# Expert loop: gate and up in chunk pairs of 1024 columns, rows fetched and returned by 0/1 permutations in split matmuls

## The diff under test

MSEQ now has pairs: GG and UU are two chunks, whose weights come as four halves of 256 rows x 1024 columns, and the seventh chunk stays single. C comes after the first gate pair, ahead of the up products. The return matrix is 0/1; the gate weight of each slot is gathered by a small matmul (slot_gates) and multiplied into the product of gate and up. X and C multiply F32R operands, hi and lo parts of y2 (split once) and of the down result (split in each job by ScalarE and VectorE). The final gain is loaded to another place.

```diff
+        for cp in range(NPR):
+            MSEQ.append(("GG", cp))
+            if cp == 0:
                 MSEQ += [("C", i) for i in range(2 * LT)]
+            else:
+                MSEQ += [("T", 2 * cp - 2), ("T", 2 * cp - 1)]
+            MSEQ.append(("UU", cp))
+            if cp == 1:
                 MSEQ.append(("P", 0))
+            if cp:
+                MSEQ += [("D", 2 * cp - 2), ("D", 2 * cp - 1)]
+        MSEQ += [("G", FC - 1), ("T", FC - 3), ("T", FC - 2), ("U", FC - 1), ("D", FC - 3), ("X", 0), ("X", 1),
+                 ("T", FC - 1), ("D", FC - 2), ("D", FC - 1)]
...
+                        elif len(kind) == 2:
+                            src = w[2 * P * half:2 * P * half + 2 * P, 2 * N * cc:2 * N * cc + 2 * N]
...
+            nc.scalar.activation(y2_hi[:, :, :], y2, ACT.Copy).then_inc(y2hi_ready, 1)
...
-                    nc.scalar.activation(ye[:, hf * N:hf * N + N], PS[:, 6 + hf, :], ACT.Copy).then_inc(ye_ready, 1)
+                    nc.scalar.activation(ye_hi[:, hf * N:hf * N + N], PS[:, 6 + hf, :], ACT.Copy).then_inc(yehi_ready, 1)
...
+            def slot_gates(j):
+                nc.vector.tensor_copy(gcur.unsqueeze(2), gatej[:, :, bass.ds(j, 1)]).then_inc(gcur_ready, 1)
...
+            def rest_down(j):
+                for hf in range(2):
+                    dve.wait_ge(yehi_ready, hf + 1 + 2 * j)
+                    nc.vector.tensor_tensor(ye_lo[:, hf * N:hf * N + N], PS[:, 6 + hf, :],
+                                            ye_hi[:, hf * N:hf * N + N].bitcast(F32), ALU.subtract).then_inc(ye_ready, 1)
+
+            def take_gates(j):
+                dve.wait_ge(gslot_full, j + 1)
+                nc.vector.tensor_copy(gslot, PS[:, 5, 0:1]).then_inc(gslot_ready, 1)
...
-                        nc.vector.tensor_tensor(hm[:, cc % 2, :], sgm[:, cc % 2, :], mv_bank(it), ALU.mult).then_inc(mv_free, 1)
+                    nc.vector.scalar_tensor_tensor(out=hm[:, cc % 2, :], in0=sgm[:, cc % 2, :], scalar=gslot, in1=mv_bank(it),
+                                                   op0=ALU.mult, op1=ALU.mult).then_inc(mv_free, 1)
...
+                    if split:
+                        pairs = [(part[:, tt, k * P:k * P + P], perm[:, tt, :]) for tt in range(LT) for part in (y2_hi, y2_lo)]
+                    else:
+                        pairs = [(y2[:, tt, k * P:k * P + P], perm[:, tt, :].bitcast(F32)) for tt in range(LT)]
+                    last = accumulate(bank[:, k4 * P:k4 * P + P], pairs)
                 last.then_inc(ma_full, 1)
 
+            def slot_gates(j):
+
+                pe.wait_ge(gcur_ready, j + 1)
+                accumulate(PS[:, 5, 0:1], [(perm[:, tt, :].bitcast(F32), gcur[:, tt:tt + 1]) for tt in range(LT)])\
+                    .then_inc(gslot_full, 1)
...
-                nc.tensor.matmul(bank, permT[:, cc // 2 * P:cc // 2 * P + P], ye[:, hf * N:hf * N + N],
-                                 start=True, stop=True).then_inc(mv_full, 1)
+                pick, h_ = permT[:, cc // 2 * P:cc // 2 * P + P], slice(cc % 2 * N, cc % 2 * N + N)
+                ins = nc.tensor.matmul(bank, pick, ye_hi[:, h_], start=True, stop=False)
+                if frees:
+                    ins.then_inc(moe_free, 1)
+                nc.tensor.matmul(bank, pick, ye_lo[:, h_], start=False, stop=True).then_inc(mv_full, 1)
...
+                            order = [(k, h_) for k in range(nk) for h_ in range(len(parts))]
+                            if final:
+                                order = [(k, h_) for h_ in range(len(parts)) for k in range(nk)]
+                            for n2, (k, h_) in enumerate(order):
+                                kk, c_ = nk * half + k, slice(h_ * N, h_ * N + N)
+                                last = three_of(banks[h_], xe_hi[:, kk, :], xe_lo[:, kk, :], hi[:, k, c_], lo[:, k, c_],
+                                                kk == 0, kk == KD - 1, frees and half == 0 and n2 == 0)
...
+                        if cc == 0:
+                            pe.wait_ge(y2lo_ready, 1)
+                            pe.wait_ge(perm_ready, 2 * LT + LT * j)
+                            slot_gates(j + 1)
+                        fetch(cc, ma_bank(it), 2 * LT + LT * j, m_a[it] - 1 + 4 + NMA * j, True)
```

More of the change, by code:

```diff
@@ L109, in backbone @@
         H = sb("H", [P, T, D])
+        H_at = nc.sbuf_base - 4 * T * D
         modb = sb("modb", [P, 4, D])
@@ L197, in backbone @@
         y2 = AT_[:, 2048:4096].rearrange("p (t d) -> p t d", t=LT)
-        fin_g = AT_[:, 0:D]
+        fin_g = modb[:, 0, :]
         RS, HS_, LEAD, NHU = 7, 6, 3, 2 * 3 * FC
+        NPR = FC // 2
         m_raw = at("m_raw", 0, [RS, HALF])
@@ L208, in backbone @@
         xe_lo = at("xe_lo", o_m + 4096, [KD, P], F32R)
-        assert o_m + 5120 <= 8 * 4096 and NHU % RS == 0 and NHU % HS_ == 0
+        ye_lo = at("ye_lo", o_m + 5120, [D], F32R)
+        assert o_m + 5120 + D <= 8 * 4096 and NHU % RS == 0 and NHU % HS_ == 0
         xe = H[:, 0, :].rearrange("p (k s) -> p k s", k=KD)
-        ye = H[:, 1, :]
+        ye_hi = nc.alloc_sbuf_tensor_at("ye_hi", [P, D], F32R, offset=H_at + 4 * D)
         hm = modb[:, 1, :].rearrange("p (b n) -> p b n", b=2)
@@ L214, in backbone @@
         macc = mod_all[:, 0:2 * D].rearrange("p (t d) -> p t d", t=LT)
-        perm = spare[:, 0:2 * P].rearrange("p (t s) -> p t s", t=LT)
-        permg = spare[:, 2 * P:4 * P].rearrange("p (t s) -> p t s", t=LT)
-        permT = spare[:, 4 * P:6 * P]
+        spare_at = mod_all_at + 4 * 16 * P
+        perm = nc.alloc_sbuf_tensor_at("perm", [P, LT, P], F32R, offset=spare_at)
+        permj = spare[:, 2 * P:4 * P].rearrange("p (t s) -> p t s", t=LT)
+        permT = nc.alloc_sbuf_tensor_at("permT", [P, LT * P], F32R, offset=spare_at + 4 * 4 * P)
+        gslot = spare[:, 6 * P:6 * P + 1]
+        gcur = spare[:, 6 * P + 8:6 * P + 8 + LT]
+        y2_hi = nc.alloc_sbuf_tensor_at("y2_hi", [P, LT, D], F32R, offset=aT_at)
+        y2_lo = nc.alloc_sbuf_tensor_at("y2_lo", [P, LT, D], F32R, offset=aT_at + 4 * LT * D)
         NJ = NE + EXTRA
@@ L263, in backbone @@
         xhi_ready, xlo_ready, th_ready = sem("xhi_ready"), sem("xlo_ready"), sem("th_ready")
-        permg_ready, moe_zeroed = sem("permg_ready"), sem("moe_zeroed")
+        permj_ready, moe_zeroed = sem("permj_ready"), sem("moe_zeroed")
+        gcur_ready, gslot_full, gslot_ready, yehi_ready, y2hi_ready, y2lo_ready = (sem(n) for n in (
+            "gcur_ready", "gslot_full", "gslot_ready", "yehi_ready", "y2hi_ready", "y2lo_ready"))
         mv_full, mv_free, ma_full, ma_free = sem("mv_full"), sem("mv_free"), sem("ma_full"), sem("ma_free")
@@ L357, in backbone, with chunks_of @@
         MSEQ = []
-        for cc in range(FC):
-            MSEQ += [("G", cc), ("U", cc)]
-            if cc == 0:
+        for cp in range(NPR):
+            MSEQ.append(("GG", cp))
+            if cp == 0:
                 MSEQ += [("C", i) for i in range(2 * LT)]
-            if cc >= 1:
-                MSEQ.append(("T", cc - 1))
-            if cc == 3:
+            else:
+                MSEQ += [("T", 2 * cp - 2), ("T", 2 * cp - 1)]
+            MSEQ.append(("UU", cp))
+            if cp == 1:
                 MSEQ.append(("P", 0))
[L366 to L373, removed]
+            if cp:
+                MSEQ += [("D", 2 * cp - 2), ("D", 2 * cp - 1)]
+        MSEQ += [("G", FC - 1), ("T", FC - 3), ("T", FC - 2), ("U", FC - 1), ("D", FC - 3), ("X", 0), ("X", 1),
+                 ("T", FC - 1), ("D", FC - 2), ("D", FC - 1)]
+        def chunks_of(it):
+            kind, cc = it
+            return [(kind[0], 2 * cc), (kind[0], 2 * cc + 1)] if len(kind) == 2 else [it]
+        NHALF = {"GG": 4, "UU": 4, "G": 2, "U": 2, "D": 2}
+        ALLSEQ = [y_ for x_ in MSEQ for y_ in chunks_of(x_)]
+        m_a = {it: i for i, it in enumerate(x_ for x_ in ALLSEQ if x_[0] in "XGP")}
+        m_v = {it: i for i, it in enumerate(x_ for x_ in ALLSEQ if x_[0] in "UTC")}
+        m_h, nh = {}, 0
+        for x_ in MSEQ:
+            if x_[0] in NHALF:
+                m_h[x_] = nh
+                nh += NHALF[x_[0]]
+        NMA, NMV = len(m_a), len(m_v)
+        assert NMA % 2 == 0 and NMV % 3 == 0 and nh == NHU and FC == 2 * NPR + 1
         def mv_bank(it):
@@ L494, in expert_loads @@
             def expert_loads(j, e):
-                for it, u in m_u.items():
-                    w = {"G": moe_gate, "U": moe_up, "D": moe_down}[it[0]][0][bass.ds(e, 1), :, :]\
+                for it, v0_ in m_h.items():
+                    kind, cc = it
+                    w = {"G": moe_gate, "U": moe_up, "D": moe_down}[kind[0]][0][bass.ds(e, 1), :, :]\
                         .rearrange("a k n -> (a k) n")
[L498 to L501, removed]
+                    for half in range(NHALF[kind]):
+                        v = v0_ + half
+                        if kind == "D":
+                            r = 4 * P * cc + 2 * P * half
                             src = w[r:r + 2 * P, :]
```

(139 more changed lines are left out.)

## What the kernel has to compute

```python
D_FF_EXPERT = 7 * D_MODEL // 2          # 3584
def _swiglu(x, w_gate, w_up, w_down):
    return (jax.nn.silu(x @ w_gate) * (x @ w_up)) @ w_down

def _moe(x, router, w_gate, w_up, w_down):
    logits = (x @ router).astype(jnp.float32)
    top_v, top_i = lax.top_k(logits, TOP_K)
    top_w = jax.nn.softmax(top_v, axis=-1)
    gates = jnp.sum(jax.nn.one_hot(top_i, N_EXPERTS, dtype=jnp.float32) * top_w[..., None], axis=-2)
    out = jnp.zeros_like(x)
    for e in range(N_EXPERTS):
        out = out + gates[..., e:e + 1] * _swiglu(x, w_gate[e], w_up[e], w_down[e])
    return out
```

## The kernel as it stood

| what | before |
|---|---|
| time, median of 3 runs | 2261.78 us |
| profiled execution, span | 2261.7 us |
| TensorE (PE) busy | 2125.3 us, 94% |
| VectorE (DVE) busy | 1471.2 us, 65% |
| ScalarE (ACT) busy | 1059.3 us, 47% |
| DMA, whole span | 492.49 MB, mean 218 GB/s |
| one load of 1 MB, gate / up / down, issue to landing | 5.2 / 5.3 / 5.0 us |

### One profiled run, no edit

How to read it: one execution, slowest core, us unless ns; L and a number is a source line. 1 busy time by engine, 2 the same in 40 slices (tenths; PEclk the granted TensorE clock), 3 DMA queues, 4 the chain that set the end, 5 groups by cost and what they waited for, 6 DMA issues and landing times.

```text
span 2261.7 us, 28281 instructions
## 1 busy us (share of the span) xinstructions
PE 2125.3 (94%) x10704; PEld 1651.1 (73%) x10704; DVE 1471.2 (65%) x1331; ACT 1059.3 (47%) x1012; POOL 75.8 (3%) x43
## 2 busy tenths in 40 slices
PE   5978979999999979998997999999999999999996
PEld 3444558888888868884945887878787887878785
DVE  1256144434444377659926888888888888888786
ACT  2023132222222243341314777676777677676774
POOL 0000000000000010004400000000000000000000
PEclk8999999999999999999997999999999999999998
DMA  9045035434443122341033999989899999989994
GB/s 320 0 170 193 11 125 174 168 134 144 137 159 130 57 73 83 106 149 75 1 112 140 361 346 336 368 316 373 312 371 334 349 349 336 372 309 366 325 372 154
DMA packets 235336, 492.49 MB, mean 218 GB/s; under 512 B 10056, under 2 KB 51432, under 8 KB 235272
## 3 DMA queue, kind: packets, MB, share of 16 engines
q1 hardware_dynamic: 231848, 490.46, 60.9%
q10 hardware_dynamic: 3232, 1.03, 0.2%
q0 software_dynamic: 192, 0.10, 0.0%
HBM read 490.51 MB, written 1.05 MB: 217 GB/s over the span
## 4 chain that ended last, share of the span: by engine, by line
PE 64%; issue 24%; DVE 8%; ACT 2%; DMA 1%; POOL 1%; SPq 0%; ACTq 0%; DVEq 0%; PEldq 0%; POOLq 0%
PE PS L1994 13%; PE PS L1998 12%; PE PS L1997 12%; PE PS L1596 9%; PE PS L1943 3%; PE PS L1731 2%; PE PS L1733 2%; PE PS L1732 2%; PE PS L1988 1%; DMA slab<-in_w_mod 1%; DVE m_lo L1426 1%; PE PS L1609 1%; PE PS L2041 1%; ACT m_hi L890 1%; PE PS L1881 1%
## 5 line engine op out<-in xcount | busy, mean ns | idle before, releaser
L1426 DVE TENSOR_TENSOR m_lo<-m_raw,m_hi 128x2048 fp32r<-128x2048 f32 x336 | 751.7, 2287 | 163.2 <-ACT m_hi L890 162.2
L890 ACT ACTIVATE m_hi<-m_raw 128x2048 fp32r<-128x2048 f32 x336 | 619.3, 1907 | 48.8 <-DMA m_raw<-in_moe_w_gate 37.8
L1994 PE MATMUL PS<-m_hi,xe_hi 128*128 128x512 f32 x896 | 354.6, 396 | 10.0 <-DVE m_lo L1426 6.0
L1998 PE MATMUL PS<-m_hi,xe_lo 128*128 128x512 f32 x896 | 349.7, 390 | 0.0
L1997 PE MATMUL PS<-m_lo,xe_hi 128*128 128x512 f32 x896 | 349.5, 390 | 0.0
L1994 PEld LDWEIGHTS PS<-m_hi,xe_hi 128*128 128x128 f32 x896 | 168.7, 188 | 49.2 <-DVE m_lo L1426 8.9
L1997 PEld LDWEIGHTS PS<-m_lo,xe_hi 128*128 128x128 f32 x896 | 168.8, 188 | 36.3 <-issue 1.9
L1998 PEld LDWEIGHTS PS<-m_hi,xe_lo 128*128 128x128 f32 x896 | 168.7, 188 | 35.5
L1994 PE MATMUL PS<-m_hi,hT_hi 128*128 128x512 f32 x448 | 179.2, 400 | 0.0
L1731 PE MATMUL PS<-a_hi,f_hi 128*128 128x512 f32 x448 | 175.4, 391 | 3.1 <-DVE a_lo L1142 1.9
L1998 PE MATMUL PS<-m_hi,hT_lo 128*128 128x512 f32 x448 | 174.9, 390 | 0.0
(11 more groups left out here) (273 smaller groups left out, 3061.4 us busy)
## 6 DMA issues: line engine op xcount, KB each, us to landing
m_raw<-in_moe_w_gate SPq DMA_DIRECT2D x112, 1024.0 KB, 5.2
m_raw<-in_moe_w_up SPq DMA_DIRECT2D x112, 1024.0 KB, 5.3
m_raw<-in_moe_w_down SPq DMA_DIRECT2D x112, 1024.0 KB, 5.0
slab<-in_w_mod SPq DMA_DIRECT2D x24, 2048.0 KB, 8.5
s_raw<-in_ssd_w_in SPq DMA_DIRECT2D x20, 1024.0 KB, 5.2
f_raw<-in_ffn_w_gate SPq DMA_DIRECT2D x14, 1024.0 KB, 5.0
f_raw<-in_ffn_w_up SPq DMA_DIRECT2D x14, 1024.0 KB, 5.0
f_raw<-in_ffn_w_down SPq DMA_DIRECT2D x14, 1024.0 KB, 4.9
```

Source lines behind the costliest of these rows:

```text
L890: nc.scalar.activation(m_hi[:, v % HS_, :], m_raw[:, v % RS, :], ACT.Copy).then_inc(moe_hi, 1)
L1426: nc.vector.tensor_tensor(m_lo[:, v % RS, :], m_raw[:, v % RS, :], m_hi[:, v % HS_, :].bitcast(F32), ALU.subtract)\
L1994: ins = nc.tensor.matmul(bank, hi, w_hi, start=start, stop=False)
L1998: return nc.tensor.matmul(bank, lo, w_hi, start=False, stop=stop)
```

## Expected

TensorE was taken to set the pace inside an expert, with gains only at the seams: 2261.8 - 7 (returns) + 2 (gates), rounded to 2256 us, range 2244 to 2283; faster 0.44, same 0.16, slower 0.40.

## Measured

Run time went up by 0.75%.

The change makes the kernel slower: 2278.72 us median (2277.71 to 2280.38, four runs) against 2261.66 us, a ratio of 1.0075 with a 95% interval of 1.0061 to 1.0089, or 17 us.

What follows compares the result with a forecast made beforehand.

Steps and rivals of the forecast that it cites:

- the same matmuls in another order: Inside an expert: taking gate and up in pairs, loaded 1024 wide, should move little, as TensorE was busy 93 of 93 us.
- the sum: Whole kernel: 2261.8 - 7 + 2, rounded to 2256 us; later evacuations and the tail were taken to roughly cancel.
- The returns: Seams of the eight experts: one-pass row returns free 2.9 us per expert, VectorE leaves 0.9, 7 us over eight.
- The fetch: Fetching rows, 3.73 us for 32 records: split into 32 matmuls, nothing won if each costs one such record.
- The gathering of the gates: At the fetch: moving the gates adds about 0.3 us in seven experts, 2 us.
- The other side: Fetch: rounded 128-column matmuls cost two records, 0.22 us, adding 3.6 us in seven experts, about 2281 us; slower 0.40.
- loading gate and up 1024 columns wide: Weight loads inside an expert: 1024-wide loading should move little, as TensorE sets the pace there.

## Review

### Why the prediction was wrong

The prediction was 2256 us, faster, with a range of 2244 to 2283 us that held the time; the kernel took 2278.72 us, 17 us slower.

**The main cause was missed.** Taking gate and up in pairs of chunks was held to be "the same matmuls in another order" that "should move little", because TensorE was busy for all 93 of 93 us inside an expert before. So the new order had no cost in the sum, and that step failed. Such a row tells that the old order had no bubble, and nothing of a new one. In the new order the transposes of two chunks' products stand directly ahead of an up pair, which waits for two PSUM banks. Up products, transposes and returns share three banks in turn, so one of the two is the bank just written by the first transposes. TensorE stood still until ScalarE (0.60 us) and VectorE (0.68 us) had emptied it: 2.21 us from the first transpose to the next matmul, where the transposes of two single chunks had taken 0.35 us each, twice in each of eight experts. With the six matmuls of the first up chunk put ahead, the second bank waited for only behind them, and nothing else touched, the changed kernel took 2255.81 us, 22.9 us less and below the 2261.69 us of the kernel before in the same comparison; with that done in one of the two pairs, 2268.08 us. The prediction had counted these banks for the returns and the first up pair, but not for the two pairs that follow.

That 2255.81 us is the time forecast is in part luck: the returns gave more than the sum had, and losses that it did not have took that back.

**The returns.** It was forecast that returning rows in one-pass matmuls, one every 0.23 us, would free 2.9 us per expert, that VectorE would keep back most of it, and that 0.9 us would be left. The mechanism was right: the fourth return and the up pair wait 0.6 and 0.5 us for VectorE. The size was too small for the whole block, which gained about 1.6 us per expert. With the return unsplit at its new place, and the wait for the gate products that goes with it, the kernel took 2285.83 us, 0.9 us per expert over the changed kernel. The other part would come from the place, where VectorE no longer has the product of gate and up to do between two returns; no run tested that by itself.

**The fetch.** Splitting it was taken to win nothing, as 32 records become 32 matmuls at the same price. That held: 0.11 us each both ways, and with the fetch unsplit again the kernel took 2279.45 us. The gathering of the gates was put at 0.3 us per expert and took 0.36 us (1597.81 to 1598.17). The sum itself, 2261.8 - 7 + 2, is 2256.8 us and rounds to 2257.

**The other side.** The way in which the time was to end slower, a rounded matmul of 128 columns at twice the price, gave nearly the right time (2281 us) for a reason that is not there. That loading gate and up 1024 columns wide moves nothing was right: with 512-wide blocks, which the same matmuls then took as wrong weights, the kernel took 2279.9 us. The experts' first matmul came 1.2 us later, which was not in the sum; that was not tested by itself.

### What to carry to other kernels

When items are merged into pairs, count the banks again: list the last results written ahead of each item, and see whether a rotation of that many banks brings one round that is still being emptied. A wait belongs directly ahead of the first instruction that needs it; here six matmuls put between a free bank and the late one were worth 22.9 us. That an engine was always busy in the old order says nothing of the waits in a new one: emptying the bank took 2.9 us there too, and cost nothing until an up product stood behind it.

### What the runs showed of the hardware

Splitting a float32 matmul into two rounded ones, one for the rounded value (hi) and one for the remainder (lo), pays by its width. At 512 columns an unsplit float32 matmul is two records of 0.46 us, 0.92 us in all (eight records in 3.69 us with the return unsplit), and a rounded one starts every 0.23 us, so hi and lo together take half. At 128 columns an unsplit one is two records of 0.11 us and a rounded one still takes 0.11 us, so hi and lo together take as long as the unsplit one. The four records of a single column in the gate gathering took 0.09 us each, so at these sizes something other than the columns sets the pace.

On that the Trainium skill, "TensorE: Matmul & The Clock Gate", section "LDWEIGHTS (loading the stationary operand)", has a weight load take the stationary operand's columns over 1.2 in nanoseconds; by it 128 columns would take 107 ns, an estimate. In the split fetch the weight loads too start every 0.11 us (1598.26 and 1598.37), which agrees with it, though each of their rows is 0.19 us long and overlaps the next. No run here varied the weight load alone.
